# Seven Strassen products for the gate and up projections of a float32 FFN, in place of eight

### Which function is being tuned?

```python
def swiglu(h, w_gate, w_up, w_down):
    return (jax.nn.silu(h @ w_gate) * (h @ w_up)) @ w_down

for i in range(DEPTH):                    # DEPTH = 2
    ...                                   # mixer i
    xp = xp + swiglu(rmsnorm(xp, ffn_norm[i]), f_w_gate[i], f_w_up[i], f_w_down[i])
    xs = xs + swiglu(rmsnorm(xs, ffn_norm[i]), f_w_gate[i], f_w_up[i], f_w_down[i])
```

### Which lines change?

The first turn of each FFN stays as it was. The other ten take gate and up by Strassen's scheme in Winograd's form: contraction (8 tiles to 2 halves of 4), hidden features (2 tiles to 2 halves) and tokens (2 halves, each in two quarters of 258) are halved, and seven products take the place of eight. Each product has 24 matmuls of 258 columns. The weight sums are made by GpSimd on the float32 units between their loads, the token sums once per FFN by VectorE and GpSimd in its first turn. Every piece of weights (512 columns; 18 in a turn) is cut into a ring of six by ScalarE and VectorE. ScalarE copies products out of PSUM, and VectorE adds them to others that are accumulated in PSUM. The down projection runs in quarters of 258 tokens over eight banks, in the last turn in token tiles of 344 as before. The units of each weight keep their size and number.

```diff
+TURNS = FG - 1
+RING = 6
+QT = T // 4
+A_PIECES, A_PRODS, A_DOWN = 18, 14, 32
+PIECE_SOURCE = (0, 1, 2, 0, 3, 1, 4)
+BANK_A, BANK_B, BANK_E = (0, 6), 2, 4
+DOWN_BANKS = (0, 1, 4, 5, 2, 3, 6, 7)
+DOWN_QUARTERS = (0, 2, 1, 3)
...
         def _(pool):
...
+            def weight_sum(i, n, unit, k, first=False):
...
+                out, one, two = {1: (aS[:, :], part(2), part(3)), 2: (part(2), part(0), part(2)),
+                                 3: (part(0), aS[:, :], part(0)), 4: (part(1), part(1), part(0))}[k]
+                pool.tensor_tensor(out, one, two, ALU.add if k == 1 else ALU.subtract).then_inc(s_step, 1)
+
+            def turn_loads(i, n, last=False):
+
+                pool.wait_ge(a_ready, AU + turns(i, n, A_PIECES, 7))
+                turn_load(i, n, 2)
+                for k in range(1, 5):
+                    weight_sum(i, n, 1, k)
+                if last:
+                    return
+                pool.wait_ge(a_ready, AU + turns(i, n, A_PIECES, 14))
+                turn_load(i + 1, n, 1)
+                pool.wait_ge(a_ready, AU + turns(i, n, A_PIECES, 18))
+                turn_load(i + 1, n, 0)
+                for k in range(1, 5):
+                    weight_sum(i + 1, n, 0, k)
...
         def _(act):
...
+            def kept(i, n, unit, k):
+
+                bank = (BANK_A[unit], BANK_E, BANK_A[unit], BANK_B)[k]
+                act.wait_ge(prod_done, AU + turns(i, n, A_PRODS, 7 * unit + (1, 3, 4, 6)[k]))
+                act.wait_ge(c_done, AU + turns(i, n, 8, 4 * unit + (-1, 0, 1, 2)[k]))
+                act.activation((aE if k == 1 else aX)[:, :, :], pair(bank), ACT.Copy).then_inc(e_kept, 1)
...
         def _(pe):
...
+            def product(i, n, unit, m):
+
+                q = 7 * unit + m
+                pe.wait_ge(a_ready, AU + turns(i, n, A_PIECES, q + 1))
+                bank = BANK_B if m in (1, 5) else BANK_E if m in (2, 4) else BANK_A[unit]
+                for b in range(2):
+                    for kc in range(4):
+                        h_, l_ = token_parts(m, kc, b)
+                        a_, r_ = [x_[q % RING][:, kc * P:(kc + 1) * P] for x_ in (pH, pL)]
+                        for y_, (lhs, rhs) in enumerate(((a_, h_), (a_, l_), (r_, h_))):
+                            mm = pe.matmul(pair(bank)[:, b, :], lhs, rhs, start=(m in (0, 1, 2, 5) and kc == 0 and y_ == 0),
+                                           stop=(kc == 3 and y_ == 2), skip_group_check=True)
+                mm.then_inc(prod_done, 1)
+
+            def ffn_turn(i, n, j0=None, last=None, n_next=None):
...
+                pe.wait_ge(a_ready, AU + turns(i, n, A_PIECES, 18))
+                pe.wait_ge(c_done, AU + turns(i, n, 8, 6))
+                pe.wait_ge(e_kept, AU + turns(i, n, 8, 8))
+                if last is not None:
+                    for x, t in enumerate(T_ORDER):
+                        for d in range(KC):
+                            if x == 0 and d == 0:
+                                pe.wait_ge(c_done, AU + turns(i, n, 8, 8))
+                                pe.wait_ge(w_ready, 2 * AU + turns(i, n, 4, 4))
...
+                for g, q in enumerate(DOWN_QUARTERS):
+                    for d in range(KC):
+                        if g == 0 and d == 0:
+                            pe.wait_ge(w_ready, 2 * AU + turns(i, n, 4, 2))
+                        if g == 0 and d == 4:
+                            pe.wait_ge(c_done, AU + turns(i, n, 8, 8))
+                        if g == 2 and d == 0:
+                            pe.wait_ge(w_ready, 2 * AU + turns(i, n, 4, 4))
+                        if g:
+                            pe.wait_ge(down_drained, 4 * AU + downs(i, n, 8 * g + d - 7))
+                        s = (14 + d // 2) % RING
+                        wv = [[x_[s][:, k * 2 * P + d % 2 * P:k * 2 * P + d % 2 * P + P] for x_ in (pH, pL)] for k in range(2)]
+                        passes(ps[:, DOWN_BANKS[d], 0:QT], wv, [[x_[:, k, quarter(q)] for x_ in (hidH, hidL)] for k in range(2)])\
+                            .then_inc(down_done, 1)
...
         def _(dve):
...
+            def outputs(i, n, unit, k):
+
+                out = columns_of((hG, hU)[unit], k % 2, k // 2)
+                dve.wait_ge(prod_done, AU + turns(i, n, A_PRODS, 7 * unit + (2, 5, 7, 7)[k]))
+                dve.wait_ge(e_kept, AU + turns(i, n, 8, 4 * unit + (1, 3, 4, 2)[k]))
+                bank = (BANK_B, BANK_E, BANK_A[unit], BANK_A[unit])[k]
+                tt(out, pair(bank), (aE if k == 3 else aX)[:, :, :], ALU.add).then_inc(c_done, 1)
...
+            def ffn_turn(i, n, first=False, last=None, n_next=None):
...
+                outputs(i, n, 1, 1)
+                scaled(i, n, 1, 1)
+                multiplied(i, n, 1)
+                piece_lo(i, n, 17)
+                hidden_lo(i, n, 1)
+                outputs(i, n, 1, 2)
+                outputs(i, n, 1, 3)
+                scaled(i, n, 1, 2)
+                scaled(i, n, 1, 3)
+                multiplied(i, n, 2)
+                multiplied(i, n, 3)
+                if last is not None:
+                    hidden_lo(i, n, 2)
+                    hidden_lo(i, n, 3)
...
```

More of the change, by code:

```diff
@@ L96, in free, with turns, downs, quarter @@
     return i * (per // NB) + (j // NB + 1)
+def turns(i, n, per, c):
+    return i * per + (n * TURNS * per - per + c)
+def downs(i, n, c):
+    return i * A_DOWN + (n * (TURNS - 1) * A_DOWN - A_DOWN + c)
+def quarter(q):
+    return slice(q * QT, (q + 1) * QT)
 def drain(j, i=0, per=0):
@@ L168, in trunk @@
     xT = sb("xT", [P, KC, T])
-    raw = sb("raw", [P, SLOTS, UW])
-    wH = sb("wH", [P, SLOTS, UW], F32R)
-    wL = sb("wL", [P, SLOTS, UW], F32R)
+    raw = [sb(f"raw{s}", [P, UW]) for s in range(2)]
+    top = ExitStack()
+    t1L = sb("t1L", [P, 4, 2, QT], F32R, top)
+    t2L = sb("t2L", [P, 4, 2, QT], F32R, top)
+    t2H = sb("t2H", [P, 4, 2, QT], F32R, top)
+    pH, pL = [], []
+    for k in range(RING):
+        if k == 2:
+            t1H = sb("t1H", [P, 4, 2, QT], F32R, top)
+        pH.append(sb(f"pH{k}", [P, 4 * P], F32R, top))
+        if k < RING - 1:
+            pL.append(sb(f"pL{k}", [P, 4 * P], F32R, top))
+    top.close()
+    top = ExitStack()
+    t1 = sb("t1", [P, 4, 2, QT], scope=top)
+    t2 = sb("t2", [P, 4, 2, QT], scope=top)
+    top.close()
+    raw.append(sb("raw2", [P, UW]))
+    sb("raw_pad", [P, 16])
+    wH, wL = [], []
+    for s_ in range(SLOTS):
+        wH.append(sb(f"wH{s_}", [P, UW], F32R))
+        wL.append(sb(f"wL{s_}", [P, UW], F32R))
     gains = sb("gains", [P, 4, KC])
-    small = sb("small", [P, 2])
+    factors = sb("factors", [P, 4 * MT + 2])
+    small = factors[:, 4 * MT:4 * MT + 2]
+    tokn = factors[:, 0:4 * MT].rearrange("p (a m) -> p a m", a=4)
     epsb = small[:, 0:1]
@@ L327, in trunk @@
     hid_hi, hid_ready = sem("hid_hi"), sem("hid_ready")
+    a_loaded = [sem(f"a_loaded{k}") for k in range(2)]
     rrope_step, rrope_done = sem("rrope_step"), sem("rrope_done")
@@ L385, in tok, with halves, columns_of, pair @@
         return slice(t * TS, (t + 1) * TS)
+    def halves(h, r, c_):
+        return h[:, 4 * r:4 * r + 4, :].rearrange("p k (b c n) -> p c k b n", b=2, c=2)[:, c_]
+    def columns_of(h, f, c_):
+        return h[:, f, :].rearrange("p (b c n) -> p c b n", b=2, c=2)[:, c_]
+    def pair(b):
+        return ps[:, b:b + 2, 0:QT]
+    def a_source(m, piece):
+        k = PIECE_SOURCE[piece % 7]
+        return aS[:, :] if k == 4 else raw[m][:, k * 4 * P:(k + 1) * 4 * P]
     def sum_index(n, t):
@@ L443, in _, with turn_load, first_loads @@
             second = U_R1 // SLOTS + 1
-            with pool.Fori(mixing + 1, second) as r:
-                for s in range(SLOTS):
-                    load(r, s)
+            def turn_load(i, n, unit):
+                pool.dma_start(raw[unit % 2][:, :], w[bass.ds(i * 3 + (W_FFN[n] - 3 + unit), 1)].rearrange("a p n -> (a p) n"))\
+                    .then_inc(a_loaded[unit % 2], 16)
+            def first_loads(n, u0):
+                pool.wait_ge(lo_ready[0], u0 // SLOTS + 1)
+                turn_load(1, n, 0)
+                pool.wait_ge(lo_ready[1], u0 // SLOTS + 1)
+                turn_load(1, n, 1)
+                pool.wait_ge(t_sum, 4 * STOOD + 3 * n + 2)
+                weight_sum(1, n, 0, 1, True)
+                weight_sum(1, n, 0, 2)
+                pool.wait_ge(t_sum, 4 * STOOD + 3 * n + 3)
+                pool.tensor_tensor(halves(hLf, 0, 1), halves(hH, 1, 0), t2[:, :, :, :], ALU.subtract).then_inc(t4_step, 1)
+                pool.wait_ge(t4_step, 2 * STOOD + 2 * n + 1)
+                pool.tensor_tensor(halves(hLf, 0, 1), halves(hLf, 0, 1), halves(hL, 1, 0), ALU.add).then_inc(t4_step, 1)
@@ new lines, in ffn_loads @@
+            def ffn_loads(n, u0):
+                first_loads(n, u0)
+                weight_sum(1, n, 0, 3)
+                weight_sum(1, n, 0, 4)
+                with pool.Fori(1, TURNS) as i:
+                    turn_loads(i, n)
+                turn_loads(TURNS, n, True)
```

(222 more changed lines are left out.)

225 lines of the change are left out of this document (170 added, 55 removed).

### What does the profiler show before the change?

One profiled execution on the slowest core, in us unless ns is written; L12 is line 12 of the kernel. 1 busy time (PEld: TensorE's weight loads), 2 busy tenths in 40 slices (PEclk: granted clock), 3 DMA queues, 4 the chain that ended last, 5 costly groups with the idle time before them and its releaser, 6 DMA issues.

```text
span 3174.5 us, 51614 instructions
## 1 busy us (share of the span) xinstructions
PE 3091.1 (97%) x20426; PEld 2890.9 (91%) x20426; DVE 1573.0 (50%) x3331; ACT 871.7 (27%) x2230; POOL 202.8 (6%) x271
## 2 busy tenths in 40 slices
PE   9999999689999999999999999999999999999999
PEld 7877878669999999999899998888889999999999
DVE  6574737557444454448131322366766454444454
ACT  6343436643111111114222121433444111111110
POOL 0000001012000000003000000011112000000000
PEclk9999999989999999999999999999999999999999
DMA  6222256567111111111313232567661111111111
GB/s 232 92 91 101 74 182 194 159 255 275 61 40 40 40 57 49 53 40 41 116 59 128 83 101 96 181 218 227 207 219 54 40 53 53 53 40 40 40 40 53
DMA packets 152985, 331.18 MB, mean 104 GB/s; under 512 B 18736, under 2 KB 72144, under 8 KB 136904
## 3 DMA queue, kind: packets, MB, share of 16 engines
q1 hardware_dynamic: 134984, 200.20, 18.9%
q0 software_dynamic: 17856, 128.98, 11.8%
HBM read 255.16 MB, written 101.76 MB: 112 GB/s over the span
## 4 chain that ended last, share of the span: by engine, by line
PE 87%; DVE 4%; DMA 4%; SPq 2%; ACT 2%; issue 1%; DVEq 0%; ACTq 0%
PE ps L1065 64%; PE ps L1087 17%; PE ps L1205 1%; DMA ret_s<-zS 1%; DMA chunk<-g_cols 1%; PE ps L1078 1%; PE ps L1388 1%; PE ps L1166 1%; DMA cb<-acc_rows 1%; PE ps L1184 1%; SPq L508 1%; PE ps L1383 0%; ACT sc L839 0%; DVE sc L1554 0%; DVE hL L1443 0%
## 5 line engine op out<-in xcount | busy, mean ns | idle before, releaser
L1065 PE MATMUL ps<-hH,wH 128*128 128x344 f32 x2880 | 921.0, 320 | 2.8 <-issue 2.1
L1065 PE MATMUL ps<-hH,wL 128*128 128x344 f32 x2880 | 919.0, 319 | 0.0
L1065 PE MATMUL ps<-hL,wH 128*128 128x344 f32 x2880 | 918.3, 319 | 0.0
L1065 PEld LDWEIGHTS ps<-hH,wH 128*128 128x128 f32 x2880 | 541.8, 188 | 4.9 <-issue 3.5
L1065 PEld LDWEIGHTS ps<-hH,wL 128*128 128x128 f32 x2880 | 541.0, 188 | 0.0
L1065 PEld LDWEIGHTS ps<-hL,wH 128*128 128x128 f32 x2880 | 540.0, 187 | 0.7
L1437 DVE TENSOR_TENSOR wL<-raw,wH 128x2048 fp32r<-128x2048 f32 x121 | 278.7, 2303 | 337.3 <-ACT wH L740 337.1
L740 ACT ACTIVATE wH<-raw 128x2048 fp32r<-128x2048 f32 x122 | 231.2, 1910 | 745.2 <-PE ps L1065 661.0
L1065 PE MATMUL ps<-hidH,wH 128*128 128x344 f32 x1056 | 339.1, 321 | 0.0
L1065 PE MATMUL ps<-hidH,wL 128*128 128x344 f32 x1056 | 338.2, 320 | 0.0
L1065 PE MATMUL ps<-hidL,wH 128*128 128x344 f32 x1056 | 338.1, 320 | 0.0
(11 more groups left out here) (199 smaller groups left out, 3689.1 us busy)
## 6 DMA issues: line engine op xcount, KB each, us to landing
raw<-in_w POOLq DMA_DIRECT2D x122, 1024.0 KB, 5.2
qkv_rows<-ot SPq DMA_DIRECT2D x72, 256.0 KB, 2.0
zS<-in_state_in SPq DMA_DIRECT2D x32, 512.0 KB, 4.6
ret_s<-zS SPq DMA_DIRECT2D x32, 512.0 KB, 5.4
kv_s<-in_cache SPq DMA_DIRECT2D x2, 8160.0 KB
qkv<-qkv_rows SPq DMA_DIRECT2D x48, 256.0 KB, 4.1
g_cols<-rw SPq DMA_DIRECT2D x48, 172.0 KB, 2.8
v_rows<-rw SPq DMA_DIRECT2D x32, 256.0 KB, 2.1
```

The costliest lines, as they stand in the source:

```text
L1065: mm = pe.matmul(out, lhs[k][a], rhs[k][b], start=(k == 0 and q == 0), stop=(k == n - 1 and q == 2))
```

### What were the times without the change?

| | |
|---|---|
| median of 3 runs | 3174.03 us (3172.45 to 3177.16) |
| span of the profiled execution | 3174.5 us |
| PE (matmul) busy | 3091.1 us, 97% |
| PEld (weight load) busy | 2890.9 us, 91% |
| DVE busy | 1573.0 us, 50% |
| ACT busy | 871.7 us, 27% |
| POOL busy | 202.8 us, 6% |
| L1065 (`passes`) on the chain that ended last | 64% |
| granted TensorE clock, mean | 0.991 |

### What was predicted before the run?

TensorE was taken to bound the FFN: 113 us saved over 20 turns, less 22 (6 idle, 6 twice in last turns, some 4 for token sums), leaves about 90 us; predicted 3085 us, between 3064 and 3125.

### What happened to the run time?

New time over old: 0.9825, so faster.

The changed kernel takes 3118.8 us (median of 4 runs, 3117.56 to 3120.95): 0.9825 of the time before, with a 95% interval of 0.9812 to 0.9839. It is 55 us faster; 90 were forecast.

The account below looks back on a forecast made before the run.

Parts of the forecast that it names:

- the token sums crowd the first turn: some 4 us in all: First turn of each FFN: eight token sums of 2064 columns, 2.3 us each, cost some 4 us in all.
- The spacing: Changed turns' matmuls: 0.456 ns a column makes about 118 ns for 258 columns, saving 5.7 us a turn, 113 us over 20.
- 39.5 us for a turn's products: Gate and up of a changed turn: 336 matmuls of 258 columns take 39.5 us, for 45.3 us before.
- The 0.3 us of idle a turn: Inside the loop, first down tile's hidden values ready after about 5.3 us, products cover 5.7; idle allowance 6 us in all.
- The wait of the last turns: Last turn of each FFN waits for all hidden values, eight VectorE operations after the last product: 6 us, twice.
- The strongest way to the other side: Weight loads set the 157 ns; 96 more matmuls cost 15 us each turn, time near 3475 us; slower overall: chance 0.08.

### Why was the prediction right in direction and too high in gain?

**The main cause of the measured gain: fewer matmul columns on an engine that never waits inside the loop.** The forecast said that TensorE bounds the FFN and that its time goes by columns. That held, within 2%: 157.3 ns for 344 columns and 119.8 for 258 are 0.457 and 0.464 ns a column. A turn of the loop went from 67.95 us (432 matmuls 157.3 ns apart) to 63.35 us (336 of them in 40.26 us for gate and up, 192 in 23.09 us for down), and in the chain these pieces follow one another without a gap. That is 4.6 us a turn and 92 us over the 20 changed turns. The kernel gained 55 of them, where 90 us were forecast; two terms of the forecast were too small, by 24 and by 21 us.

**The step that failed: "the token sums crowd the first turn: some 4 us in all".** The first turns, whose matmuls the change left alone, lost 14.3 and 13.6 us, 27.9 us in place of 4. The forecast counted the sums' work, but gave no working for the 4 us and did not ask where in the turn it falls. The last two sums and the first cuts (subtractions that leave the low part of a sum) stand in VectorE's queue among the drains of the down tiles (a drain adds a finished tile to the residual and frees its PSUM bank). A down tile takes TensorE 0.94 us (six matmuls), a drain takes VectorE 0.44 us, and six PSUM banks carry about 5.6 us of delay. Between six drains VectorE had to do two sums and one cut of 2.3 us each, with two sums just ahead. TensorE ran out of banks three times in the second FFN's turn, by 2.50, 0.98 and 3.56 us, and four times in the first's, by 9.4 us in all. With 0.8 us ahead of each first product the waits are 18.0 of the 27.9 us.

Two things made it larger. GpSimd builds one of the four sums of tokens in the same microseconds, and a VectorE operation that reads two operands from SBUF did not run until GpSimd's was done: the cut `t3L` took 5.71 us, and 2.29 us with GpSimd's two operations cut to 64 columns. And behind the idle of 3.56 us the granted clock was 0.50, its lower level (1.2 GHz in place of 2.4), for some 5 us: the 72 matmuls that followed took 13.98 us in place of 11.3. Most of the 9.9 us that are no waits are matmuls slowed in this way.

Shown by runs: with GpSimd's two operations narrowed the first turns were 5.9 and 5.5 us shorter (3107.6 us in all); with VectorE's eight sums narrowed the second was 8.7 us shorter (3102.9 us); with both, 13.1 and 12.7 us (3092.5 us), TensorE waited no more for drains in the down tiles, and their clock was 1.00. Some 2 us of the 27.9 stayed. So neither engine alone is the cause: the sums fill the queue, and the other engine's operations stretch what is left in it.

**The spacing was sized a little low, and that cost nearly as much.** The forecast took the 0.456 ns a column of 344 and 512 columns and had 118 ns for 258, 113 us in 20 turns. (Its 39.5 us for a turn's products belongs to 117.6 ns; at 118 they are 39.6, which gives the 113.) Measured were 119.8 ns in the products and 120.3 ns in down: 1.1 us a turn, 21 us in all. What makes these 2 ns no run shows. The 0.3 us of idle a turn that was allowed (6 us) did not appear, as the hidden values were ready in time.

**The wait of the last turns was right:** 12 us forecast, 10.8 us measured (5.4 us in each FFN). That was read from the trace; no run took it away.

The sum: 92 us in the loop and last turns, less 27.9 in the first turns, less 10.8 in the last, is 53 us; 55 were measured. Some 2 us lie elsewhere: the changed kernel's first FFN starts 1.7 us earlier (at 721.87 us for 723.59), and the work ahead of it is the same.

**The strongest way to the other side** was that weight loads, not columns, set the 157 ns. They don't, but the rival was nearer than the forecast thought. With the products cut to 192 columns the spacing fell only to 111 ns, and with 64 columns of weights in place of 128 it fell on to 89 ns, while the records of the loads went from 192 to 136 ns. So the weight load sets a floor of 111 ns, as far as these runs show (64 columns of weights also halve the rows that a matmul writes), and 258 columns stand just above it. The Trainium skill, "TensorE: Matmul & The Clock Gate", section "LDWEIGHTS (loading the stationary operand)", puts a weight load in ns at its columns divided by 1.2, which makes an estimate of 107 ns for 128 columns. The spacing of 111 ns lies 4 ns above that, and the records' 56 ns for 64 columns 3 ns above an estimate of 53 by the same formula.

On GpSimd and VectorE holding each other, the Trainium skill, "GPSIMD Engine Reference", section "8. Key points", says that GpSimd shares its SBUF interfaces with VectorE, and that it contends, among others, with VectorE's instructions that have two SBUF inputs. The trace agrees: the cut with two SBUF operands took 5.71 us in place of 2.29, while four drains, with one operand in PSUM, took 1.77 us, 0.44 each, beside GpSimd's second operation.

### What carries over to other kernels?

When arithmetic is traded for preparation on other engines, don't only add up their busy time: look at the few microseconds in which the preparation falls, what must drain there, and how many buffers carry the delay. Here VectorE, busy for 59% of the span, stalled TensorE three times in a row. Before cutting a matmul's moving columns further, compare its spacing with the floor that the weight load sets: at 258 columns (119.8 ns) only 9 ns were left to win, and at 192 the spacing stood at 111 ns, though with half the weight columns it was 89.

### What did the runs show of the hardware that was not expected?

- A stream of fp32r matmuls of 192 columns, each with a weight load of its own of 128 by 128, ran 111 ns apart; with 64 columns of weights 89 ns apart.
- VectorE and GpSimd operations that each read two operands from SBUF went one after the other: GpSimd's second token operation took 5.79 us beside `t3L` and `pL`, and those took 5.71 and 2.63 us for 2.29 and 0.67.
- Behind an idle of 3.56 us TensorE's matmuls were 0.29 us apart for some 5 us, at a granted clock of 0.50, its lower level, in place of 0.157 at 1.00. After an idle of 2.50 us the spacing was 0.157 us for about 1.5 us and then 0.29 in the second FFN; in the first FFN an idle of the same length was followed by no lower level.
